# Neighbourhood attention on key tiles of 8 rows by 16 columns, V and ones as the stationary operand, projections spread among the items, output banks copied out by ACT

## What was changed

A key tile is now 8 grid rows by 16 columns, still 128 keys. There are 16 tiles a head, and each meets only the queries that can see it (RQ and CQ: 11 to 15 rows by 24 or 32 columns, 264 to 480 queries). K is copied out of PSUM in the order of the tiles, and the hidden state that V is projected from is copied in that order once a layer. An item (a slot) is one tile of one head: one score matmul, one exponential, one or two multiplications by the table, and two or three output matmuls, for which V with 64 columns of ones is stationary and P moves, so the output comes out transposed, with its sums on 64 partitions. Four banks hold the output of all 2,048 queries of a head; ACT copies each out when its last tile is in. The sums go through DRAM to be inverted on 128 partitions by DVE and come back as a broadcast; DVE multiplies two heads later. Projections of the next head pair are spread over the slots of this one, and those of V are done for four heads at a time. The branch and gate weights are loaded as bf16 during the last heads, and the transposes and casts are gone.

```diff
+RQ = [(0, 12), (5, 20), (13, 28), (21, 32)]
+CQ = [(0, 24), (8, 40), (24, 56), (40, 64)]
+TAB_AT = [0, 23 * 24, 23 * 56, 23 * 88]
...
+    i = np.arange(128)[:, None] // 16
+    j = np.arange(128)[:, None] % 16
+    out = []
+    for ci, (c0, c1) in enumerate(CQ):
+        kc, qc = ci * 16 + j, np.arange(c0, c1)[None, :]
+        start = np.clip(qc - 8, 0, 48)
+        col_ok = (kc >= start) & (kc < start + 16)
+        dc = np.clip(kc - qc + 15, 0, 30)
+        for at in range(23):
+            if at < 15:
+                dr = i - (at - 3)
+                row_ok = (dr >= -4) & (dr <= 3)
+            elif at < 19:
+                dr = i - (at - 15)
+                row_ok = dr == dr
+            else:
+                dr = 24 + i - (28 + at - 19)
+                row_ok = dr == dr
...
+N_ITEM = 16
+N_SLOT = 16 * N_ITEM
+LAG = 2
+KQ_ORDER = [("k", 0), ("q", 0), ("q", 1), ("k", 1), ("q", 2), ("k", 2), ("q", 3), ("k", 3)]
+def _tab_parts(ri):
+    if ri == 0:
+        return [(0, 4, 15), (4, 8, 7)]
+    if ri == 3:
+        return [(0, 7, 0), (7, 4, 19)]
+    return [(0, 15, 0)]
+def _projection_plan():
+    first = [(k, 0, n) for k, n in KQ_ORDER] + [("v", 0, n) for n in range(8)]
+    blocks, slots, done = list(first), [[] for _ in range(N_SLOT)], [[] for _ in range(N_SLOT + 1)]
+    for hp in range(8):
+        mine = []
+        if hp // 2 + 1 < 4:
+            mine += [("v", hp // 2 + 1, (hp % 2) * 4 + n) for n in range(4)]
+        if hp + 1 < 8:
+            mine += [(k, hp + 1, n) for k, n in KQ_ORDER]
+        units = [(len(blocks) + b, e) for b in range(len(mine)) for e in range(8)]
+        blocks += mine
+        for i, (p, e) in enumerate(units):
+            s = hp * 32 + i * 32 // len(units)
+            slots[s].append((p, e))
+            if e == 7:
+                done[s + 1].append(p)
+    return len(first), blocks, slots, done
+N_FIRST, BLOCKS, SLOT_UNITS, SLOT_DONE = _projection_plan()
+def attention_phase(K, l):
...
+            QT = [K.sb(sa, "QT", [128, S_TOK], BF16) for _ in range(2)]
+            KT = [K.sb(sa, "KT", [128, S_TOK], BF16) for _ in range(2)]
+            Vt = [K.sb(sa, "Vt", [128, 2 * NT, 192], BF16) for _ in range(2)]
+            tab = [K.sb(sa, "tab", [128, TAB_N], BF16) for _ in range(2)]
+            PR = [K.sb(sa, "PR", [128, 480], BF16) for _ in range(3)]
+            PT = [K.sb(sa, "PT", [128, 480], BF16) for _ in range(4)]
...
+        psA = [K.ps(st, "psA", [128, 512], F32) for _ in range(2)]
+        psS = [K.ps(st, "psS", [128, 512], F32) for _ in range(2)]
+        psO = [K.ps(st, "psO", [128, 512], F32) for _ in range(4)]
...
+        def item(s):
+            return s // N_ITEM, (s // N_ITEM) % 2, (s % N_ITEM) // 4, s % 4
+        def full_banks(s):
+            return {7: [0], 11: [1], 15: [2, 3]}.get(s % N_ITEM, [])
...
+            def project(p, e):
+                kind, i, n = BLOCKS[p]
+                bank = psA[p % 2]
+                if e == 0:
+                    if p >= 2:
+                        taken_out(pe, p - 2)
+                    if kind == "v":
+                        pe.wait_ge(wv_d[i % 2], (l, i))
+                    else:
+                        pe.wait_ge(wqk_d[i % 2], (l, i))
+                if kind == "v":
+                    tt, k0 = e // 4, (e % 4) * 2
+                    t = 2 * n + tt
+                    pe.wait_ge(hTp_ev, (l, t // 4))
+                    for kc in (k0, k0 + 1):
+                        ins = pe.e.matmul(bank[:, tt * 256:(tt + 1) * 256], lhsT=hTp[:, kc, t * 128:(t + 1) * 128], rhs=wv[i % 2][:, kc, :], start=kc == 0, stop=kc == 7)
+                else:
+                    c0 = 0 if kind == "q" else 128
+                    ins = pe.e.matmul(bank[:], lhsT=wqk[i % 2][:, e, c0:c0 + 128], rhs=K.hT[:, e, n * 512:(n + 1) * 512],
+                                      start=e == 0, stop=e == 7)
+                if e == 7:
+                    ins.then_inc(pA.sem, pA.up((l, p)))
+            def scores(s):
+                h, hh, ri, ci = item(s)
+                hp = h // 2
+                for n in range(RQ[ri][0] // 8, (RQ[ri][1] - 1) // 8 + 1):
+                    pe.wait_ge(q_ev, (l, hp, n))
+                pe.wait_ge(k_ev, (l, hp, ri))
+                if s >= 2:
+                    pe.wait_ge(s_exp, (l, s - 2))
+                w = CQ[ci][1] - CQ[ci][0]
+                nq = (RQ[ri][1] - RQ[ri][0]) * w
+                rows = slice(hh * 64, hh * 64 + 64)
+                t = ri * 4 + ci
+                pe.e.matmul(psS[s % 2][:, 0:nq], lhsT=KT[hp % 2][rows, t * 128:(t + 1) * 128],
+                            rhs=QT[hp % 2][rows, :].rearrange("p (r w) -> p r w", w=64)[:, RQ[ri][0]:RQ[ri][1], CQ[ci][0]:CQ[ci][1]],
+                            start=True, stop=True).then_inc(s_ps.sem, s_ps.up((l, s)))
+            def outputs(s):
+                h, hh, ri, ci = item(s)
+                P = h // 4
+                t = ri * 4 + ci
+                pe.wait_ge(v_ev, (l, P, t // 2))
+                pe.wait_ge(ones_ev, l)
+                pe.wait_ge(s_p, (l, s))
+                r0, r1 = RQ[ri]
+                c0, c1 = CQ[ci]
+                w = c1 - c0
+                for q in range(r0 // 8, (r1 - 1) // 8 + 1):
+                    ra, rz = max(r0, q * 8), min(r1, q * 8 + 8)
+                    first = ci == 0 and (ri == 0 or q * 8 >= RQ[ri - 1][1])
+                    if first and h > 0:
+                        pe.wait_ge(os_ev, (l, h - 1, q))
+                    ins = pe.e.matmul(psO[q][:].rearrange("p (r w) -> p r w", w=64)[:, ra - q * 8:rz - q * 8, c0:c1],
+                                      lhsT=Vt[P % 2][:, t * 2 + (h // 2) % 2, hh * 64:hh * 64 + 128],
+                                      rhs=PT[s % 4][:, (ra - r0) * w:(rz - r0) * w], start=first,
+                                      stop=(s % N_ITEM, q) in ((7, 0), (11, 1), (15, 2), (15, 3)), skip_group_check=True)
+                ins.then_inc(pv.sem, pv.up((l, s)))
+            for t in range(NT):
+                pe.wait_ge(K.ev("hT"), (h_before, t))
+            for p in range(N_FIRST):
+                for e in range(8):
+                    project(p, e)
+            for s in range(N_SLOT + LAG):
+                if s < N_SLOT:
+                    scores(s)
+                    for p, e in SLOT_UNITS[s]:
+                        project(p, e)
+                if s >= LAG:
+                    outputs(s - LAG)
+            def gates(n, c):
+                k = n * 8 + c
+                if k >= 2:
+                    pe.wait_ge(gate, (l, k - 2))
+                else:
+                    taken_out(pe, len(BLOCKS) - 2 + k)
+                for kc in range(8):
+                    ins = pe.e.matmul(psA[k % 2][:], lhsT=wga[:, kc, c * 128:(c + 1) * 128], rhs=K.hT[:, kc, n * 512:(n + 1) * 512],
+                                      start=kc == 0, stop=kc == 7)
+                ins.then_inc(g_ps.sem, g_ps.up((l, k)))
...
+            def take(p):
+                kind, i, n = BLOCKS[p]
+                if kind == "k":
+                    return
+                act.wait_ge(pA, (l, p))
+                if kind == "q":
+                    if i >= 2:
+                        act.wait_ge(s_ps, (l, (i - 1) * 32 - 1))
+                    act.e.activation(out=QT[i % 2][:, n * 512:(n + 1) * 512], in_=psA[p % 2][:], func=AF.Copy,
+                                     scale=0.125).then_inc(q_ev.sem, q_ev.up((l, i, n)))
+                else:
+                    if i >= 2:
+                        act.wait_ge(pv, (l, (i - 1) * 64 - 1))
+                    act.e.copy(out=Vt[i % 2][:, n * 4:(n + 1) * 4, :].rearrange("p a (b d) -> p a b d", d=64)[:, :, 0::2, :],
+                               in_=psA[p % 2][:].rearrange("p (a b d) -> p a b d", a=4, b=2)).then_inc(v_ev.sem, v_ev.up((l, i, n)))
+            def take_o(s):
+                h = s // N_ITEM
+                for q in full_banks(s):
+                    act.wait_ge(pv, (l, s))
+                    if h >= 2:
+                        act.wait_ge(sum_out, (l, h - 2))
+                        act.wait_ge(norm, (l, h - 2, q))
+                    act.e.copy(out=OS[h % 2][:, q * 512:(q + 1) * 512], in_=psO[q][:]).then_inc(os_ev.sem, os_ev.up((l, h, q)))
+            def table(h, ci):
+                act.wait_ge(tab_d[h % 2], (l, h))
+                a, z = TAB_AT[ci], (TAB_AT + [TAB_N])[ci + 1]
+                act.e.activation(out=tab[h % 2][:, a:z], in_=tab[h % 2][:, a:z], func=AF.Exp).then_inc(tab_e.sem, tab_e.up((l, h, ci)))
+            for p in range(N_FIRST):
+                take(p)
+            for ci in range(4):
+                table(0, ci)
+            for s in range(N_SLOT):
+                h, hh, ri, ci = item(s)
+                act.wait_ge(s_ps, (l, s))
+                if s >= 3:
+                    act.wait_ge(s_p, (l, s - 3))
+                nq = (RQ[ri][1] - RQ[ri][0]) * (CQ[ci][1] - CQ[ci][0])
```

(172 more changed lines are left out.)

319 lines of the change are left out of this document (70 added, 249 removed).

## The computation

```python
GRID_W, NA_HEADS, NA_HEAD_DIM, WIN_R, WIN_C = 64, 16, 64, 8, 16
def neighbourhood_attention(q, k, v, rpb):
    ...
    def row_block(args):
        r, q_row = args
        r0 = jnp.clip(r - kr // 2, 0, rows - kr)
        k_rows = lax.dynamic_slice_in_dim(kg, r0, kr, axis=1)
        v_rows = lax.dynamic_slice_in_dim(vg, r0, kr, axis=1)
        k_nb = k_rows[:, :, col_idx]
        v_nb = v_rows[:, :, col_idx]
        ...
        sc = jnp.einsum('bwhd,brwkhd->bhwrk', q_row, k_nb).astype(jnp.float32) + bias[None]
        p = jax.nn.softmax(sc.reshape(bsz, h, GRID_W, kr * kc), axis=-1)
        ...
        return jnp.einsum('bhwrk,brwkhd->bwhd', p, v_nb)
    ...
ya = neighbourhood_attention(...) @ w_attn_br
gates = jax.nn.sigmoid(gate + b_gate)
merged = gates[:, :, 0] * ya + gates[:, :, 1] * ys
```

## Where the time went without the edit

| what | value |
|---|---|
| median time of the kernel, 3 runs | 6260.23 us |
| span of the profiled execution, slowest core (core 3) | 6251.4 us |
| spans of the 8 cores | 6213.0 to 6251.4 us |
| PE busy in the span | 4882.7 us (78%), 30376 matmuls |
| ACT, DVE, POOL busy | 2520.2 (40%), 2932.1 (47%), 1276.1 us (20%) |
| mean granted TensorE clock, core 3 | 0.786 |
| first projection matmul (L415) of layer 0 starts | 132.1 us |
| first gate matmul (L610) of layer 0 starts | 664.1 us |

### Profiler output for the unedited kernel

The page is one execution under the profiler, slowest core; times in us unless marked ns, Lnnn a source line. Parts: engine busy times, 40 slices in busy tenths (PEclk is TensorE's granted clock), DMA queues, the critical chain, the costliest instruction groups (busy, mean ns, idle before and its releaser), DMA issues. The chain is left out here.

```text
span 6251.4 us, 98213 instructions; the slowest of 8 cores (6213.0 to 6251.4 us)
## 1 busy us (share of the span) xinstructions
PE 4882.7 (78%) x30376; PEld 2423.1 (39%) x30376; DVE 2932.1 (47%) x7204; ACT 2520.2 (40%) x6031; POOL 1276.1 (20%) x1398
## 2 busy tenths in 40 slices
PE   2999778888888657599769977888888884767994
PEld 1454344444444323244334534444444441333441
DVE  5655235444455423254656542444444443332547
ACT  2545245555555512311135442555555553223120
POOL 0000013333333311112100000333333331112120
PEclk9676887777777678799866768777777775888996
DMA  4111210000000142412121111000000004224111
GB/s 131 27 32 28 73 26 18 19 18 18 18 18 8 41 155 95 148 61 74 38 59 27 32 61 42 19 13 17 18 18 19 18 8 148 95 70 153 62 61 54
DMA packets 107146, 319.34 MB, mean 51 GB/s; under 512 B 10000, under 2 KB 62352, under 8 KB 90256
## 3 DMA queue, kind: packets, MB, share of 16 engines
q1 hardware_dynamic: 83824, 216.24, 10.4%
q0 software_dynamic: 22816, 96.81, 6.6%
HBM read 300.76 MB, written 67.11 MB: 59 GB/s over the span
## 5 line engine op out<-in xcount | busy, mean ns | idle before, releaser
L1262 POOL TENSOR_TENSOR s_MT<-s_E,s_CBT 128x512 bf16<-128x512 bf16 x512 | 604.8, 1195 | 544.3 <-ACT s_E L1107 531.7
L1107 ACT ACTIVATE s_E<-p_bk,s_bias_tok 128x128 bf16<-128x128 f32 x2048 | 572.9, 373 | 141.9 <-PE p_bk L929 115.5
L1502 PE MATMUL p_psH<-s_hT,s_w 128*128 128x512 bf16 x2048 | 474.5, 396 | 133.0 <-DVE s_w L1572 120.3
L475 ACT ACTIVATE s_PR<-p_psS 128x512 bf16<-128x512 f32 x704 | 412.9, 599 | 329.7 <-PE p_psS L438 321.2
L1250 POOL TENSOR_TENSOR s_xdec<-s_xs_bf,s_dtdec 128x256 bf16<-128x256 bf16 x480 | 306.9, 657 | 1141.1 <-ACT s_xs_bf L1032 667.2
L1518 PE MATMUL p_fpsO<-s_w,s_ffu 128*128 128x512 bf16 x2048 | 489.6, 403 | 57.0 <-DVE s_acc L1590 57.0
L875 PE MATMUL p_bk<-s_hT,s_Wg 128*128 128x512 bf16 x2048 | 486.9, 397 | 48.1 <-DMA s_Wg<-w_g 40.3
L1548 ACT ACTIVATE s_rl<-p_psH 128x512 f32<-128x512 f32 x256 | 152.6, 598 | 687.5 <-PE p_psH L1502 671.4
L1346 PE MATMUL p_mpsY<-s_yTb,s_wssd 128*128 128x512 bf16 x1024 | 245.8, 396 | 199.0 <-DMA s_yTb<-yTd 199.0
L1590 DVE TENSOR_TENSOR s_acc<-s_acc,p_fpsO 128x512 f32<-128x512 f32 x512 | 348.8, 687 | 100.8 <-PE p_fpsO L1518 94.6
L438 PE MATMUL p_psS<-s_QT,s_KT 64*128 64x256 bf16 x1408 | 387.4, 378 | 0.0
(11 more groups left out here) (187 smaller groups left out, 8269.1 us busy)
## 6 DMA issues: line engine op xcount, KB each, us to landing
s_stg<-w_ff SPq DMA_DIRECT2D x64, 1024.0 KB, 5.2
hres<-s_ln_xn POOLq DMA_DIRECT2D x48, 512.0 KB, 5.4
s_Wg<-w_g POOLq DMA_DIRECT2D x16, 1536.0 KB, 11.9
s_stg<-w_gate SPq DMA_DIRECT2D x16, 1024.0 KB, 8.5
yTd<-s_yTst SPq DMA_DIRECT2D x64, 256.0 KB, 2.1
s_stg<-w_ssd SPq DMA_DIRECT2D x16, 1024.0 KB, 8.0
s_yTb<-yTd SPq DMA_DIRECT2D x8, 2048.0 KB, 11.7
s_hin<-hres SPq DMA_DIRECT2D x32, 512.0 KB, 4.9
```

The costliest lines, as they stand in the source:

```text
L475: act.e.activation(out=PR[k % 4][:], in_=psS[k % 4][:], func=AF.Exp).then_inc(s_exp.sem, s_exp.up((l, hp, k)))
L1107: ins = act.e.activation(out=E[d_][:, cc * 128:(cc + 1) * 128], in_=bk[3 + d_][:, cc * 128:(cc + 1) * 128], func=AF.Exp, bias=s.bias_tok[: ...
L1262: pool.e.tensor_tensor(out=MT[r % 2][d_][:], in0=E[d_][:], in1=CBT[:, cb * 4:(cb + 1) * 4, :].rearrange("p a b -> p (a b)"), op=ALU.mult). ...
L1502: ins = pe.e.matmul(psH[j % 2][:], lhsT=w1[fb % 2][:, kc, fc * 128:(fc + 1) * 128], rhs=K.hT[:, kc, n * 512:(n + 1) * 512], start=kc == 0, ...
```

## Timing with the edit

New time over old: 0.947, so faster.

The changed kernel took 5,948 us where the kernel before took 6,254 to 6,260 us; the ratio is 0.947, with an interval of 0.932 to 0.962. The profiled execution has a span of 5,947.6 us on its slowest core, 303.8 us less than before. In some executions of each kernel the cores of one die had a lower granted clock and took some per cent longer; all numbers here are from the others, or from the die that was not disturbed.

What follows compares the result with a forecast made beforehand. TensorE was taken to set the pace, with small matmuls at half clock; a layer's terms, 221 + 32 + 29 + 40 + 115 = 437 us, save 416 us in two, less 20 us for clock dips: 5,860 us, range 5,730 to 6,060.

Steps and rivals of the forecast that it cites:

- What bounded the stage: Attention: TensorE sets the pace, projections at full clock, items at half clock with PE full, some 0.83 us an item.
- The pace of a slot: Head pairs 0 to 5: 0.95 us of PE and 0.99 us of ACT, both uneven, taken as 1.15 us a slot.
- the gain of 208 us a layer: First projection to last gate matmul: about 645 us falls to 437 us a layer, 416 us less in two.
- The sum: Layer, first projection to last gate matmul: 221 + 32 + 29 + 40 + 115 = 437 us.
- The round trip of the sums: Sums through DRAM: no term in the forecast, only the claim against it that DVE waits 3 us a head.
- the last two head pairs: Head pair 6 was given 32 us, and pair 7, without projections, 29 us.
- The slots of pairs 0 to 5: Slots with three projection units each: 192 slots at 1.15 us, 221 us.
- the first projections: Start of a layer, behind the key-tile copy on DVE: 40 us.
- the part behind the last score: Branch and gate matmuls keep 108 us, 44 us of casts and transposes go; with a tail 115 us.
- the 20 us that the prediction gave back for dips of the clock: Whole kernel: 20 us given back, since a stage with PE two thirds busy was granted 0.81.
- The rival: Mixed slots stay at half clock, 1.9 us; DVE waits 3 us a head: 6,270 us; within 2% 0.07, slower 0.02.

## Afterwards

### Why the prediction was right, and which of its terms were off

**The main cause.** The kernel went from 6,254 to 5,948 us mainly because the projections were spread among the slots, where their full matmuls keep TensorE's clock up and occupy it while ACT and DVE work on the scores. With the same tiles and the same instructions, but each pair's projections in one block, and the weight loads early in both, the kernel took 6,088 us; with them spread it took 5,875 us. That is 213 us, or 110 us a layer over the slots, with a mean clock of 0.70 in them in the blocked form and 0.93 in the spread one. The new tiles, in the blocked form, took the slots of layer 0 only from 459 us to 418 us, 41 us a layer. The third part is read from the traces and no run left it out: from the last score matmul to the last gate or branch matmul layer 0 went from 158 us to 115 us, 43 us a layer, because the stage between attention and its output products is gone and the gate matmuls start 2.4 us after the scores. Against these gains stand 37 us a layer of stops for weights and a first projection stage that is 7 us longer. Spread projections 110, tiles 41 and output part 43, less 37 and 7, are 150 us a layer, and 641 us became 490 us.

**What bounded the stage was read correctly.** The prediction said that the items ran at half clock with TensorE full, 0.83 us each, and the projections at full clock, and that the two mixed would go at full clock. The trace shows 0.98 and 0.99 in the slots with projections, PE busy 74.5 of 75 us, and 0.55 in the last head pair, which has none. The Trainium skill (TensorE: Matmul & The Clock Gate, What's actually happening) calls 1.2 GHz the default and says that activity of the array releases the throttle. The trace shows both levels, and among the items of before PE busy in 5.00 of 5 us at 1.2 GHz: that an engine is busy in the profile did not bring the full clock here.

**The pace of a slot was right, for a partly wrong reason.** It was put at 1.15 us, from 0.95 us of PE work and 0.99 us of ACT work that are uneven. Measured were 230 us for 192 slots, 1.20 us each. But ACT was busy only 52 of 75 us, 0.84 us a slot, and wasn't near the limit: the durations of its instructions add up to 0.97 us a slot, as forecast, but most of them begin about 0.1 us before the one ahead has ended. It was PE that was full, and its work was put too low. One slot in the timeline:

```profile
222.28 0.09 PEld L501 LDWEIGHTS p_psS<-s_QT,s_KT 64*128 64x128 bf16 x1
222.29 0.28 PE L501 MATMUL p_psS<-s_QT,s_KT 64*128 64x264 bf16 x1
222.50 0.33 PEld L484 LDWEIGHTS p_psA<-s_hT,s_wqk 128*128 128x128 bf16 x3
...
223.40 0.09 PEld L501 LDWEIGHTS p_psS<-s_QT,s_KT 64*128 64x128 bf16 x1
```

It takes 1.12 us, for three full projections (0.64 us) and 264 score and 352 output columns (0.26 us at full clock). The 264 score columns are 0.11 us of matmul, but the next weights begin to load 0.21 us after that matmul began; ahead of the next score matmul there is a like pause. No run took these pauses away. The table pieces on ACT took 836 ns for 736 elements, more than the prediction's slope would give, and it cost nothing.

**The step that failed: the gain of 208 us a layer left out the supply of the weights.** The sum had no term for loads, and it forecast 437 us from the first projection to the last gate or branch matmul. Layer 0 took 490 us, 53 us more, and the gain was 150 us (the layer before had taken 641 us, not 645 us). Of the 53 us, 40 us are three stops of 15, 14 and 11 us, in which TensorE, ACT and DVE all but stand still for weights that POOL issued at the moment they were needed, behind a table of 644 KB. With these loads issued one head earlier and nothing else changed, the stops were gone, a layer's slots took 308 us instead of 345 us, and the kernel 5,875 us. The Trainium skill (DMA: Bandwidth & Descriptors, Rules for kernel authors) says to issue a DMA early, compute, and wait on its semaphore late; the runs agree, with 73 us in two layers.

**The round trip of the sums was a second term put at nothing.** The sum gave the last two head pairs 61 us together. They took 72 us beside the stop; with the weight loads early they took 75 us, and with the sums not sent through DRAM either 60.5 us. So the sizes were right for slots that wait for no sums, and the waits add 11 to 15 us a layer. In the six pairs before, with three projections a slot, the round trip cost 3 us at most.

**The other terms** nearly cancel. The slots of pairs 0 to 5 took 11 us more than forecast without the stops, the first projections 10 us less (30 us against 40 us), and the part behind the last score 115 us, as forecast. That the kernel with early loads came to 5,875 us, so near to the 5,860 us of the prediction, is thus in part luck: these two errors offset each other, and the 20 us that the prediction gave back for dips of the clock stood in for most of the waits for sums.

**The rival came only in small part.** It held that the small score matmuls would keep mixed slots at half clock, 1.9 us each, and that DVE would wait 3 us a head for sums that go through DRAM. The clock was full. The wait exists, but with the round trip left out the kernel gained 30 to 35 us and not 96 us, and nearly all in the last two pairs, where slots are shorter and 4 MB of branch and gate weights (8 loads) are coming in. Where no projections lie between the scores, as in the blocked form, it shows all along: there DVE waited 42 us a layer for sums, against 28 us with the projections spread.

**Open.** How much of the 213 us is the clock and how much the hiding is read from busy times, not switched off one by one. Of the 110 us that the blocked form needs more for the slots of layer 0, PE is busy for 68 us with the same matmuls at a lower clock, and stands still for 42 us. With two useless full matmuls in each slot without projections the clock was 0.97 instead of 0.70, and the kernel still took 6,082 to 6,089 us: PE's own work fell to that of the spread form (by estimate 285 us, against 288 us), but the useless matmuls cost 106 us. So the full gain needs matmuls that hold the clock up and that have to be done anyway. A blocked form at full clock without added work was not run. Nor were the items of before with spread projections, so what spreading is worth is known for the new tiles only.

### What to carry to other kernels

Where small matmuls wait on ACT and DVE at half clock, with PE nearly full, and large independent matmuls run in a block of their own, spread the large ones among the small: here that was worth 110 us a layer, and fewer and larger small matmuls by themselves 41 us. Then look at what the faster stage consumes: a load whose buffer has long been free can still be issued too late, because its engine issues in order and waits for another load's buffer first, so go from the first instruction that needs it back by its landing time, with what is issued ahead of it. For such a stop look for windows in which all engines stand and DMA is busy; an average of busy shares doesn't show it.

### What was not expected of the hardware

In the form with the projections in blocks, one useless full matmul in each of the other slots was worse than none (6,126 against 6,088 us), and two were level. With one, windows of 10 us show the clock at 1.00 at first, and 0.50 after a stretch in which PE waited (core 3):

```profile
200.00:210.00 10.00, 9.42 (x57) 4.08 (x56) 4.53 (x21) 8.52 (x20) 1.07 (x2) 1.00 0.11 17
210.00:220.00 10.00, 7.46 (x42) 2.89 (x39) 3.40 (x12) 6.74 (x14) 0.00 (x0) 0.85 0.55 105
220.00:230.00 10.00, 10.00 (x36) 3.23 (x34) 5.44 (x18) 5.24 (x12) 0.54 (x1) 0.50 0.60 122
```

At 0.50 PE is full with 36 matmuls in 10 us, while at 1.00 it did 57: once it had fallen, the clock stayed down through 10 us in which PE was never idle in the profile's sense, and came back with the next block of projections.
